# A hybrid sparse-attention layer: x is scaled on ScalarE in the key projection, and the SiLU gate is built from tanh from query tile 3 on

## The diff under test

ScalarE takes over the scaling of x in the key projection: VectorE only makes the reciprocal, and a new semaphore tells ScalarE of it. ScalarE scales tiles 0 and 1 ahead of the loop and then tile t + 2 between its reading of keys and of values of tile t. Loads and transposes wait for ScalarE's semaphore. Gates of query tiles 3 to 6 take the way of those from 7 on.

```diff
-TANH_FROM = 7
+TANH_FROM = 3
...
+        a_xn1 = sem("a_xn1")
...
-        v_xn1 = sem("v_xn1")
+        v_rx = sem("v_rx")
...
             def load_x(t):
                 if t >= 3:
-                    e.wait_ge(v_xn1, t - 2)
+                    e.wait_ge(a_xn1, t - 2)
                     e.wait_ge(d_x[t % 3], 16 * (t // 3))
...
             def x_transpose(t):
-                e.wait_ge(v_xn1, t + 1)
+                e.wait_ge(a_xn1, t + 1)
...
+            def scale_x(t):
+                k = t % 2
+                e.wait_ge(v_rx, t + 1)
+                act(xn_a[k][:], xt_a[t % 3][:], AF.Copy, scale=st_a[k][:, 2:3]).then_inc(a_xn1, 1)
+
...
             rms(0)
+            scale_x(0)
             rms(1)
             copy_hT(0)
+            scale_x(1)
             rms(2)
...
                 read_keys(t)
+                if t + 2 < NT:
+                    scale_x(t + 2)
                 read_values(t)
                 key_std(t)
...
             def rms(t):
-                k = t % 2
                 e.wait_ge(a_rms, t + 1)
-                e.reciprocal(out=st_a[k][:, 2:3], in_=st_a[k][:, 1:2]).then_inc(v_ord, done.tick())
-                e.wait_ge(v_ord, done.n)
-                ts(xn_a[k][:], xt_a[t % 3][:], st_a[k][:, 2:3], None, ALU.mult).then_inc(v_xn1, 1)
+                e.reciprocal(out=st_a[t % 2][:, 2:3], in_=st_a[t % 2][:, 1:2]).then_inc(v_rx, 1)
```

More of the change, by code:

```diff
@@ L585, in store @@
                 e.dma_start(out=y[i * 128:(i + 1) * 128, :], in_=xr[:]).then_inc(d_y, 16)
-            e.wait_ge(v_xn1, NT)
+            e.wait_ge(a_xn1, NT)
             e.wait_ge(a_sq, NT)
```

## What the kernel has to compute

```python
h = x * rsqrt(mean(x * x, axis=-1) + 1e-6) * norm_gain
proj = h @ w_in                                    # queries, keys, values, gates z_n, z_d, indexer
q, k = rope(rms_norm(heads(q))), rope(rms_norm(heads(k)))
...
score = sum_h relu(qi[h] @ ki) * wi[h]             # indexer; top 256 keys of each query
o_dsa = softmax(q_d @ k_d[top256]) @ v_d[top256]
o_nsa = g0 * o_cmp + g1 * o_sel + g2 * o_win
mixed = concat(o_nsa * silu(z_n), o_dsa * silu(z_d))
y = x + mixed @ w_out
```

## Baseline

| | before |
|---|---|
| median of 3 runs | 1628.14 us (1612.38 to 1641.24) |
| profiled execution | 1611.91 us, span 1610.4 us on the slowest core |
| cores | 1605.3 to 1610.4 us |
| TensorE busy | 1222.0 us, 76% of the span |
| VectorE busy | 1162.9 us, 72% |
| ScalarE busy | 1091.1 us, 68%, of it 26.9 us in 21 table loads |
| GpSimd busy | 739.5 us, 46% |

### Profiler output for the unedited kernel

How to read it: one execution, slowest core, us unless ns; L and a number is a source line. 1 busy time by engine, 2 the same in 40 slices (tenths; PEclk the granted TensorE clock), 3 DMA queues, 4 the chain that set the end, 5 groups by cost and what they waited for, 6 DMA issues and landing times.

```text
span 1610.4 us, 36311 instructions; the slowest of 8 cores (1605.3 to 1610.4 us)
## 1 busy us (share of the span) xinstructions
PE 1222.0 (76%) x10973; PEld 617.4 (38%) x11124; DVE 1162.9 (72%) x1927; ACT 1091.1 (68%) x1402; POOL 739.5 (46%) x854
## 2 busy tenths in 40 slices
PE   2676766766788787787878787887878878879886
PEld 1444544422333333333433333433334333334442
DVE  3777775268767778887979697868969689689400
ACT  2555553456656767677686878778797796788874
POOL 2568864778674575471726171704417035020201
PEclk9989997877877999789999999999999899899998
DMA  7555644200101100101010001010000100000001
GB/s 225 147 167 158 173 141 133 86 22 7 51 7 43 45 16 18 44 3 45 13 34 16 30 2 44 2 44 2 16 30 2 44 2 2 29 2 2 28 2 40
DMA packets 37608, 77.08 MB, mean 48 GB/s; under 512 B 6832, under 2 KB 16048, under 8 KB 37168
## 3 DMA queue, kind: packets, MB, share of 16 engines
q1 hardware_dynamic: 37424, 74.75, 15.6%
HBM read 66.34 MB, written 8.39 MB: 46 GB/s over the span
## 4 chain that ended last, share of the span: by engine, by line
PE 37%; DVE 17%; ACT 16%; issue 15%; POOL 8%; DMA 4%; DVEq 1%; SPq 1%; ACTq 0%; POOLq 0%; another core or an unknown queue 0%
PE p_pp L626 18%; ACT s_ET L902 11%; PE p_ff L626 11%; PE p_oo L626 7%; DVE s_SC L1115 4%; DVE s_junk L1306 3%; DMA s_wst<-wQ 3%; POOL s_ktmp2a L1460 2%; ACT s_junk L902 2%; POOL s_ktmpb L1481 1%; PE p_ff L629 1%; POOL s_wQb L1453 1%; DMA s_xta<-x_all 1%; DVE s_kbufa L1107 1%; DVE s_krota L1107 1%
## 5 line engine op out<-in xcount | busy, mean ns | idle before, releaser
L902 ACT ACTIVATE s_ET<-p_pp 128x1024 bf16<-128x1024 f32 x644 | 650.3, 1025 | 145.7 <-PE p_oo L626 142.2
L1306 DVE TENSOR_SCALAR_CACHE_REDUCE s_junk<-s_SC,s_thr 128x512 uint8<-128x512 f32 (+14 forms) x165 | 429.6, 2604 | 18.2 <-DVE s_thr L1107 0.5
L626 PEld LDWEIGHTS p_oo<-s_Vaug,s_ET 128*128 128x128 bf16 x4960 | 227.5, 101 | 176.8 <-issue 104.3
L626 PE MATMUL p_oo<-s_Vaug,s_ET 128*128 128x65 bf16 x4960 | 271.0, 200 | 12.8 <-ACT s_OcmpA L902 10.4
L1115 DVE SCALAR_TENSOR_TENSOR s_SC<-s_junk,s_wi,s_SC 128x512 f32<-128x512 bf16 (+1 forms) x213 | 162.0, 761 | 43.6 <-ACT s_junk L902 24.0
L626 PE MATMUL p_pp<-s_QnT,s_KT 64*128 64x512 bf16 x696 | 147.1, 416 | 59.2 <-ACT s_ET L902 54.8
L1481 POOL TENSOR_TENSOR s_OselA<-s_OselA,s_cfB 128x512 f32<-128x512 f32 x16 | 17.1, 1071 | 364.5 <-DVE s_cfB L1107 139.8
L626 PE MATMUL p_pp<-s_i,s_negd 128*128 128x512 bf16 x483 | 159.2, 402 | 9.8 <-issue 9.2
L902 ACT ACTIVATE s_junk<-p_ff 128x1024 bf16<-128x1024 f32 (+1 forms) x142 | 139.6, 983 | 39.3 <-PE p_ff L626 22.5
L626 PE MATMUL p_pp<-s_QdT,s_KT 64*128 64x512 bf16 x544 | 112.1, 402 | 70.2 <-ACT s_ET L902 63.8
L626 PE MATMUL p_ff<-s_wQb,s_xhb 128*128 128x512 bf16 (+1 forms) x598 | 147.0, 378 | 20.9 <-ACT s_xhb L902 13.5
(11 more groups left out here) (180 smaller groups left out, 2087.2 us busy)
## 6 DMA issues: line engine op xcount, KB each, us to landing
s_xta<-x_all SPq DMA_DIRECT2D x32, 512.0 KB, 4.2
s_wst<-wQ SPq DMA_DIRECT2D x32, 291.5 KB, 4.1
s_wst<-w SPq DMA_DIRECT2D x32, 256.0 KB, 3.6
s_xt<-x_own SPq DMA_DIRECT2D x16, 512.0 KB, 3.8
s_xr<-x_own SPq DMA_DIRECT2D x16, 512.0 KB, 3.6
y<-s_xr SPq DMA_DIRECT2D x16, 512.0 KB, 2.7
s_wst<-wO SPq DMA_DIRECT2D x16, 256.0 KB, 3.1
s_csa<-cs_all SPq DMA_DIRECT2D x32, 64.0 KB, 1.8
```

What stands on the lines that cost most here:

```text
L626: return e.matmul(out, lhsT=lhsT, rhs=rhs, start=start, stop=stop, skip_group_check=True)
L902: return e.activation(out=out, in_=in_, func=func, **kw)
L1306: e.tensor_scalar(out=junk8[:, 0:n], in0=SC[:, 0:n], scalar1=thr[:, 0:1], scalar2=None, op0=ALU.is_ge, op1=ALU.add, accum_out=thr[:, 1:2]) ...
```

## Measured

The edit saved 0.50% of the run time.

The kernel takes 1607.25 us (median of 21 runs) where before takes 1614.60 us (21 runs): ratio 0.9950, 95% interval 0.9939 to 0.9962, so about 8 us faster. In some runs TensorE is granted a lower clock on one die (four of the eight cores), and the time is longer; the ratios leave those runs out and the medians don't.

What follows compares the result with a forecast made beforehand. It took the rotated-key loop to bound the projection and awaited masks to matter in query tiles 3 to 6. Projection 0, gates plus 3, minus 2, plus 1: 2 us slower; leaning above that, 1,618 us, range 1,606 to 1,640.

Steps and rivals of the forecast that it cites:

- a lean towards the slower ones: Whole kernel: before's timed runs lie between 1,612 and 1,641 us, the profiled one at 1,612, so forecast above the sum.
- The key projection, put at 0 us: Key projection, 32 tiles: removing VectorE's 0.95 us scaling only lengthens its GpSimd wait; 0, give or take 1 us.
- ScalarE had room: Key projection: ScalarE gets about 1 us more per tile but idles 1.19 us ahead of the root, which isn't late.
- The gates, put at 2 us of loss: Query tiles 3 to 6, gates through tanh: plus 3, minus 2, plus 1, so 2 us slower.
- the step for tile 3: Query loop: VectorE stands 3.7 us, works 1.3 us; mask near 427 instead of 422.3 us, costing about 3 us.
- that of tiles 4 and 5: Query tiles 4 and 5: VectorE absorbs the multiply while waiting for the output projection; ScalarE's gain, 1 us each, may show.
- tile 6's (put at plus 1): Query tile 6: VectorE's multiply adds about 1 us ahead of an awaited mask.
- The size of the multiply: Query tiles 3 to 6: VectorE gains a 128x1024 multiply of about 1.3 us, behind the ninth of eleven search passes.
- The strongest way to slower: Root delayed 1.04 us in each of 32 projection tiles, mask waits plus 6 us: 39 us, 1,651 us; chance 0.05.

## Afterwards

### Why the prediction was right in its range and wrong in its main term

It said 1,618 us, from 2 us of loss and a lean towards the slower ones of before's timed runs. The measured median is 1607.25 us against 1614.60 us, a gain of 0.5%. "Within 2%" held, the direction of the sum did not. That the time still lies in the range, 1.25 us above its lower end, is luck: a gain was missed, a loss was put too small, and the two errors have opposite signs.

**The key projection, put at 0 us, is what failed.** The step was: VectorE's scaling (0.95 us) runs while GpSimd swaps halves, VectorE afterwards still waits 0.83 us for GpSimd, so taking it away only lengthens the wait. This took GpSimd's time as given. It wasn't: the second swap took 1.17 us beside the scaling and 0.72 us without it, and the swap is on the loop that sets the pace. A tile went from 7.18 to 6.73 us, and the stage's last reading of keys began 11.9 to 14.8 us earlier.

**This is the main cause of the measured gain:** VectorE's `tensor_scalar` of 128x1024 held up a GpSimd swap on which the rotated keys wait. With ScalarE scaling alone, and the gates as before, the kernel took 0.9951 of the time. With ScalarE scaling and VectorE repeating it for nothing, the gain was gone (ratio 1.0020, swap 1.17 us). With VectorE scaling as before, in the form that also sums its output, VectorE's instruction grew to 1.28 us, the swap fell to 0.73 us, and the kernel took 0.9914 of the time, 1598.90 us. So neither ScalarE nor VectorE's relief is needed for it.

The Trainium skill states this contention under "SBUF — State Buffer", section "Who interferes with whom": VectorE and GpSimd share one pair of memory ports, whoever issues first holds it for the whole instruction, and `tensor_scalar` can take it in its fast modes, but not in the form that writes its accumulator. The trace agrees: the swap took 1.17 us beside the plain form and 0.73 us beside the accumulating one. It grew by 0.45 us where the records of the two instructions overlap by 0.59 us, so the hold-up does not cover the whole overlap as recorded.

That ScalarE had room was right: the root of the key squares came 0.1 us after the sums, as before. That the trace of before already held the comparison was missed: its last three tiles, with nothing to scale, had the 0.72 us swap and a pitch of 6.78 us.

**The gates, put at 2 us of loss, were right in sign and too small.** With them alone the kernel took 1.0029 of the time, 4 to 5 us more. The mechanism of the step for tile 3 (the gate's sums come too late for the place behind the ninth search pass, VectorE stands, the mask of tile 2 and TensorE come late by about 3 us) was seen: VectorE stood 2.4 to 4.1 us, and TensorE waited 4.0 us. The prediction let TensorE's scores begin at 423.9 us; in the trace of before they begin at 423.12.

Term by term: with the gates alone, and as the mean of the cores, the time from TensorE's scores behind one mask to those behind the next grew by 2.1 us where tile 3's gate lies (put at plus 3) and by 1.3 us in the two intervals with the gates of tiles 4 and 5 (put at minus 2), and shrank by 0.1 us at tile 6's (put at plus 1). So the term that failed is that of tiles 4 and 5, where VectorE was to absorb the multiply. In the full change TensorE waited for four masks, 15.7 us on the profiled core with the longest 6.7 us, against 5.1 us in two on that of before. At the longest (core 7, tile 4's mask, counted from the scores behind tile 3's) TensorE came after 53.3 us instead of 56.8 and the mask was ready after 59.6 us instead of 55.2. TensorE's coming sooner fits the table loads that ScalarE saved, but this was not separated. The size of the multiply was off too: put at 1.3 us, it took 1.2 to 1.3 us for tiles 4 and 5 and 2.2 us for tile 3.

With the multiply moved behind the mask, the gates alone took 0.9979 of the time: the place of the multiply made the loss.

The strongest way to slower, the root of the keys delayed by 1 us in every tile, did not come.

What stays open: scaling on ScalarE alone (0.9951) gains less than the accumulating form on VectorE (0.9914) at the same pitch of 6.73 us. Over the timed runs the means of the cores' spans are 1597.2 and 1593.2 us, but in the two executions with a trace they are 1595.6 and 1594.9 us, so no trace shows where the difference lies. Open is also why the full change (0.9950) isn't slower than scaling on ScalarE alone: between the masks of tiles 1 and 5 its cores took 229.9 us on average, against 224.8.

### What to carry to other kernels

When an engine waits for another, ask whether its own earlier instruction made the other slow: compare the duration of the awaited instruction in tiles where the neighbour has nothing to do. Where GpSimd is on the path, a VectorE form that is slower by itself can be the faster one (1.28 us in place of 0.95 us won 0.9%). Put work that is needed later behind the instruction that somebody waits for now: the same multiply, with the gates alone, lost 0.3% ahead of the mask and won 0.2% behind it.

### What the runs showed of the hardware

A wait can cost TensorE more than itself. After the 4.03 us wait for tile 2's mask in the full change, 22 matmuls took 5.30 us at a granted clock of 0.52, nearly all at the 1.2 GHz level; with the multiply behind the mask TensorE waited 1.36 us there and the same 22 took 2.84 us at 1.00, the 2.4 GHz level. Busy time and granted clock of these two stretches (columns: PE, PEld, DVE, ACT, POOL, then PEclk, DMA share, GB/s), the full change first:

```profile
413.40:418.70 5.30, 5.30 (x22) 1.91 (x22) 0.22 (x1) 1.02 (x1) 4.74 (x7) 0.52 0.00 0
```

```profile
409.96:412.80 2.84, 2.84 (x22) 1.24 (x22) 1.90 (x2) 1.02 (x1) 2.25 (x5) 1.00 0.22 29
```

The hold-up can also fall on VectorE. In the usual tile of the kernel before, VectorE's scaling began 0.36 us ahead of GpSimd's second swap (120.95 and 121.31 us), and the swap was held up. Once on each core the scaling began later than usual after its reciprocal, on core 4 at 193.15 us beside a swap of 193.17 us. Then the swap took 0.72 us and the scaling 1.28 us instead of 0.95:

```profile
193.15 1.28 DVE L1111 TENSOR_SCALAR s_xna<-s_xta,s_st1a 128x1024 bf16<-128x1024 f32 x1 [0.46 <-DVE s_st1a L1131]
```

```profile
193.17 0.72 POOL L1460 TENSOR_TENSOR s_ktmp2a<-s_kbufa,s_csa 128x256 f32<-128x256 f32 x1
```

So which of the two pays changes with their starts; the rule behind it was not tried.

The first swap takes about 1.18 us in every kernel here; VectorE's product of the keys with the cosines, with two inputs in SBUF, runs 0.59 us of it. And the multiply of tile 3's gate, also with two inputs in SBUF, took 2.24 us in the full change (406.24 to 408.48 us) beside a GpSimd product that took 1.78 us; at tile 4's gate the same product ended before the multiply began and took 1.04 us, and the multiply took 1.27 us (core 7):

```profile
407.60 1.78 POOL L1488 TENSOR_TENSOR s_qr<-s_ktmpb,s_qrs 128x512 bf16<-128x512 f32 x1 [0.20 <-POOL s_ktmpb L1488]
```

```profile
460.39 1.04 POOL L1488 TENSOR_TENSOR s_qr<-s_ktmpb,s_qrs 128x512 bf16<-128x512 f32 x1 [0.20 <-PE p_ff L627]
```

That these two are the same hold-up fits the rows, but it was not tried.
